# Second query block computed inside the key and value stage, one filling and one gate slot per key or value slot

## What was changed

"own" 11 leaves the stretch ahead of the kv slots and becomes the first filling among them. The filling is put in order 11, 12, 13, then the two halves of `w_proj_a`. Each kv slot from the fourth on is followed by one filling and one gate slot (two of each at slots 20, 36 and 52), where before some had two gate slots and no filling and the last ten no filling. Ten landing buffers are in use from the second kv block on, instead of from the twelfth slot of the first. Gate sums get a third buffer, gate rows 0 and 1 are spread into the bank TRN of the attention's scores, rows 2 and 3 into NAT after the last kv slot, and the waits and the banks of `proj_a` follow.

```diff
@@ weight_slots
-    slots += block("own", 10) + block("own", 11)
-    fill = block("own", 12) + block("proj_a", 0, HEADS) + block("proj_a", 1, HEADS) + block("own", 13)
+    slots += block("own", 10)
+    fill = block("own", 11) + block("own", 12) + block("own", 13) + block("proj_a", 0, HEADS) + block("proj_a", 1, HEADS)
     gates = [slot for c in range(4) for slot in block("gate", c)]
     for i, slot in enumerate(slot for b in range(4) for slot in block("kv", b)):
-        fills = 1 if i < 24 or 28 <= i < 36 or 38 <= i < 54 else 0
-        count = 2 if 24 <= i < 28 else 0 if i in (28, 29) or i >= 62 else 1
-        slots += [slot] + fill[:fills] + gates[:count]
-        del fill[:fills], gates[:count]
+        count = 0 if i < 3 else 2 if i in (20, 36, 52) else 1
+        slots += [slot] + fill[:count] + gates[:count]
+        del fill[:count], gates[:count]
...
-VALUES_FROM = AT["kv", 0, 11]
+VALUES_FROM = AT["kv", 1, 0]
...
-        gsum = [mrow[:, :], cz[:, :, :].rearrange("p k n -> p (k n)")]
-        SPREAD_AT = [PLACE[AT["kv", i // KT, i % KT]] for i in (27, 37, 56, 63)]
+        gsum = [mrow[:, :], cz[:, :, :].rearrange("p k n -> p (k n)"), con[:, 1:5, :].rearrange("p k n -> p (k n)")]
...
-        PROJ_A_BANK, PROJ_BANK = (NAT, NAT, NAT, 0), (2, 3)
+        SPREAD_AT = [V_AT[0] + 24, V_AT[0] + 30, V_AT[1] + 2, V_AT[1] + 6]
+        SPREAD_BANK = (TRN, TRN, NAT, NAT)
+        PROJ_A_BANK, PROJ_BANK = (NAT, NAT, 0, 1), (2, 3)
@@ gate_part, gate_add (VectorE)
-                total = gsum[c % 2]
+                total = gsum[c % 3]
                 if k == 0:
-                    if c >= 2:
-                        dve.wait_ge(s["gate_ps"], c - 1)
+                    if c >= 3:
+                        dve.wait_ge(s["gate_ps"], c - 2)
...
-                    dve.tensor_tensor(g, bank(NAT), g, ALU.add).then_inc(s["gate_sb"], 1)
+                    dve.tensor_tensor(g, bank(SPREAD_BANK[c]), g, ALU.add).then_inc(s["gate_sb"], 1)
...
-            steps += [(SPREAD_AT[c] + 5, gate_add(c)) for c in range(4)]
+            steps += [(SPREAD_AT[c] + 3, gate_add(c)) for c in range(4)]
@@ score, gate_spread (TensorE)
                     if h == 4:
                         pe.wait_ge(s["o_lo"], HEADS + 4)
+                        pe.wait_ge(s["gate_sb"], 2)
...
-                    if c < 2:
-                        pe.wait_ge(s["mrg_a"], c + 1)
+                    if c == 0:
+                        pe.wait_ge(s["o_lo"], HEADS + 4)
                     elif c == 2:
-                        pe.wait_ge(s["own_free"], 14)
+                        pe.wait_ge(s["mrg_a"], 2)
                     else:
                         pe.wait_ge(s["gate_sb"], c)
-                    mm(bank(NAT), ones[:, :], gsum[c % 2], start=True, stop=True).then_inc(s["gate_ps"], 1)
+                    mm(bank(SPREAD_BANK[c]), ones[:, :], gsum[c % 3], start=True, stop=True).then_inc(s["gate_ps"], 1)
@@ own, kv, proj_a (TensorE)
-                if k == 0 and b == 12:
+                if k == 0 and b == 11:
                     pe.wait_ge(s["u_sb"], HEADS)
-                if k == 0 and b == 13:
-                    pe.wait_ge(s["gate_sb"], 2)
+                if k == 0 and b > 11:
+                    pe.wait_ge(s["own_free"], b)
...
-                three(ps[:, 2 + b % 2 if b < 12 else NAT, :], Hh[:, k, OWN], Hl[:, k, OWN], n, k == 0, k == KT - 1).then_inc(s["used"], 1)
+                three(ps[:, 2 + b % 2 if b < 11 else NAT, :], Hh[:, k, OWN], Hl[:, k, OWN], n, k == 0, k == KT - 1).then_inc(s["used"], 1)
...
-                    pe.wait_ge(s["own_free"], 12)
+                    pe.wait_ge(s["own_free"], 11)
...
                 if k == 0 and j == 0:
-                    pe.wait_ge(s["own_free"], 13)
+                    pe.wait_ge(s["own_free"], 14)
                 if k == 0 and j == 1:
-                    pe.wait_ge(s["gate_sb"], 1)
-                if k == 0 and j == 2:
-                    pe.wait_ge(s["gate_sb"], 4)
-                if k == 0 and j == 3:
-                    kv_all_free(pe, 3)
+                    pe.wait_ge(s["mrg_a"], 1)
+                if k == 0 and j >= 2:
+                    pe.wait_ge(*kv_free(3, j - 2))
```

More of the change, by code:

```diff
@@ L733, in go @@
                 def go():
-                    z = ps[:, 2 + b % 2 if b < 12 else NAT, :]
+                    z = ps[:, 2 + b % 2 if b < 11 else NAT, :]
                     act.wait_ge(s["used"], USED[LAST_SLOT["own", b]])
@@ L1930, in own @@
                     pe.wait_ge(s["ada_row"], 8)
-                if k == 0 and 2 <= b < 12:
+                if k == 0 and 2 <= b < 11:
                     pe.wait_ge(s["own_free"], b - 1)
-                if k == 0 and b == 12:
+                if k == 0 and b == 11:
                     pe.wait_ge(s["u_sb"], HEADS)
-                if k == 0 and b == 13:
-                    pe.wait_ge(s["gate_sb"], 2)
+                if k == 0 and b > 11:
+                    pe.wait_ge(s["own_free"], b)
                 if b == 0:
                     h_ready(pe, k)
-                three(ps[:, 2 + b % 2 if b < 12 else NAT, :], Hh[:, k, OWN], Hl[:, k, OWN], n, k == 0, k == KT - 1).then_inc(s["used"], 1)
+                three(ps[:, 2 + b % 2 if b < 11 else NAT, :], Hh[:, k, OWN], Hl[:, k, OWN], n, k == 0, k == KT - 1).then_inc(s["used"], 1)
             def kv(n, b, k, t):
```

## The computation

```python
def layer(x, c, conv_buf, s0, k_cache, v_cache, p, prompt):
    mod = jax.nn.silu(c) @ ada_w + ada_b
    shift, scale, gate = jnp.split(mod, 3, axis=-1)
    h = rms_norm(x, norm_w) * (1 + scale[:, None, :]) + shift[:, None, :]
    z = h @ w_in
    (qkv_a, gate_a, b_a, a_a, q_b, k_b, v_b, gate_b, m_a, m_b) = jnp.split(z, _split_points(), axis=-1)
    o_a, new_buf, s_new = gdn_branch(qkv_a, gate_a, b_a, a_a, conv_buf, s0, conv_w,
                                     a_log, dt_bias, gdn_norm_w)
    q = rms_norm(q_b.reshape(Bsz, T, ATT_HEADS, ATT_HD), q_norm_w)
    k = rms_norm(k_b.reshape(Bsz, T, ATT_HEADS, ATT_HD), k_norm_w)
    v = v_b.reshape(Bsz, T, ATT_HEADS, ATT_HD)
    ...
    o_b = o_b.reshape(Bsz, T, ATT_W) * jax.nn.silu(gate_b)
    merged = jax.nn.sigmoid(m_a) * (o_a @ w_proj_a) + jax.nn.sigmoid(m_b) * (o_b @ w_proj_b)
    y = x + gate[:, None, :] * (merged @ w_out)
    return y, new_buf, s_new, k_new, v_new
```

## The kernel as it stood

| what | before |
|---|---|
| time, median of 3 runs | 1038.67 us (1035.1 to 1042.02) |
| time of the profiled execution | 1038.42 us |
| its span on the slowest core, core 5 | 1036.6 us |
| spans of the eight cores | 1020.9 to 1036.6 us |
| granted TensorE clock, mean of each core | 0.958 to 0.977 |
| TensorE matmuls busy | 928.7 us, 90% of the span |
| GpSimd busy | 559.8 us, 54% |
| VectorE busy | 545.9 us, 53% |
| ScalarE busy | 439.9 us, 42% |
| DMA moved | 200.98 MB, mean 194 GB/s |
| chain that ended last | PE 62%, DMA 15%, DVE 10%, POOL 6%, issue 3% |

### Its profile

How to read it: one execution, slowest core, us unless ns; L and a number is a source line. 1 busy time by engine, 2 the same in 40 slices (tenths; PEclk the granted TensorE clock), 3 DMA queues, 4 the chain that set the end, 5 groups by cost and what they waited for, 6 DMA issues and landing times.

```text
span 1036.6 us, 17106 instructions; the slowest of 8 cores (1020.9 to 1036.6 us)
## 1 busy us (share of the span) xinstructions
PE 928.7 (90%) x6436; PEld 677.0 (65%) x6436; DVE 545.9 (53%) x965; ACT 439.9 (42%) x955; POOL 559.8 (54%) x515
## 2 busy tenths in 40 slices
PE   1577788789999999999999998999888998898997
PEld 0122135667868787877878786678666887677764
DVE  1012354356664637455454637655874547546954
ACT  1222123534545454454545455633333333335743
POOL 2000236466757667576767767836763357634532
PEclk9989888889999999999999999999999999898999
DMA  8899984455655646555555646758788667888996
GB/s 228 256 311 279 305 252 102 105 143 120 153 128 130 170 123 173 147 148 137 150 148 132 175 120 192 225 169 250 223 190 268 182 198 246 220 225 247 274 299 213
DMA packets 145285, 200.98 MB, mean 194 GB/s; under 512 B 11293, under 2 KB 79126, under 8 KB 144564
## 3 DMA queue, kind: packets, MB, share of 16 engines
q1 hardware_dynamic: 136704, 184.59, 64.0%
q10 hardware_dynamic: 8052, 14.66, 4.8%
q0 software_dynamic: 448, 0.65, 0.6%
HBM read 197.20 MB, written 2.66 MB: 193 GB/s over the span
## 4 chain that ended last, share of the span: by engine, by line
PE 62%; DMA 15%; DVE 10%; POOL 6%; issue 3%; ACT 2%; SPq 0%; ACTq 0%; POOLq 0%; DVEq 0%
PE ps L1900 27%; PE ps L1924 15%; DMA wide_raw<-in_ada_w 10%; POOL wlo L608 3%; PE ps L1647 3%; PE ps L1893 3%; DMA raw<-in_w_in 3%; PE ps L1589 2%; PE ps L1919 2%; DVE wlo L608 1%; PE ps L1718 1%; PE ps L1705 1%; DMA late_raw<-in_w_out 1%; DVE xT L1380 1%; ACT whi L601 1%
## 5 line engine op out<-in xcount | busy, mean ns | idle before, releaser
L608 POOL TENSOR_TENSOR wlo<-raw,whi 128x512 fp32r<-128x512 f32 x190 | 261.2, 1384 | 182.0 <-ACT whi L601 181.7
L1900 PE MATMUL ps<-whi,H 128*128 128x512 f32 x876 | 324.3, 420 | 18.7 <-POOL wlo L608 10.6
L601 ACT ACTIVATE whi<-raw 128x512 fp32r<-128x512 f32 x279 | 171.7, 633 | 152.7 <-PE ps L1900 59.1
L1900 PEld LDWEIGHTS ps<-whi,H 128*128 128x128 f32 x876 | 167.4, 191 | 67.0 <-POOL wlo L608 16.4
L1900 PE MATMUL ps<-wlo,H 128*128 128x512 f32 x438 | 173.7, 397 | 0.0
L1924 PE MATMUL ps<-H,whi 128*128 128x512 f32 x352 | 120.5, 424 | 1.3 <-POOL wlo L608 1.3
L608 POOL TENSOR_TENSOR Ol<-raw,Oh 128x512 fp32r<-128x512 f32 x69 | 94.5, 1379 | 43.1 <-ACT Oh L601 42.8
L1893 PE MATMUL ps<-wide_raw,cz 128*32 128x512 f32 x256 | 71.6, 727 | 46.1 <-DMA wide_raw<-in_ada_w 44.8
L608 DVE TENSOR_TENSOR wlo<-raw,whi 128x512 fp32r<-128x512 f32 x89 | 79.7, 896 | 62.5 <-ACT whi L601 62.0
L1900 PEld LDWEIGHTS ps<-wlo,H 128*128 128x128 f32 x438 | 84.1, 192 | 16.8 <-issue 4.6
L1554 POOL TENSOR_TENSOR H<-xT,H 128x512 fp32r<-128x512 f32 x12 | 17.7, 1484 | 118.0 <-ACT H L905 118.0
(11 more groups left out here) (322 smaller groups left out, 1685.2 us busy)
## 6 DMA issues: line engine op xcount, KB each, us to landing
raw<-in_w_in SPq DMA_DIRECT2D x351, 256.0 KB, 3.8
wide_raw<-in_ada_w SPq DMA_DIRECT2D x64, 512.0 KB, 9.9
raw<-in_ada_w SPq DMA_DIRECT2D x43, 256.0 KB, 4.5
vB<-in_w_in SPq DMA_DIRECT2D x33, 256.0 KB, 4.5
late_raw<-in_w_out SPq DMA_DIRECT2D x32, 256.0 KB, 7.8
vB<-in_ada_w SPq DMA_DIRECT2D x21, 256.0 KB, 5.4
raw<-in_w_out SPq DMA_DIRECT2D x20, 256.0 KB, 7.3
late_raw<-in_w_proj_b SPq DMA_DIRECT2D x18, 256.0 KB, 6.1
```

Of the source, the lines that this page charges most:

```text
L601: act.activation(for_split(part(n, 0), n), for_split(landing(n), n), ACT.Copy).then_inc(s["hi"], 1)
L608: eng.tensor_tensor(for_split(part(n, 1), n), for_split(landing(n), n), for_split(part(n, 0), n).bitcast(F32), ALU.subtract).then_inc(s[se ...
L1900: ins = mm(out, x, part(n, low), start=first and m == 0, stop=final and m == 2)
```

## A guess before measuring

The prediction took TensorE to bound this part. About 3 us from moving own 11 and the shorter first wait, plus 3 from even gates, minus 2 at the end, made 4 us less: 1034.5 us, range 1024 to 1044.

## On the chip

Slower: a run takes 1.2% more time than it did.

The change made the kernel slower: 1053.69 us, median of 4 runs (1051.13 to 1054.96), against 1039.5 us, the median of four runs of the kernel before. The ratio is 1.012, 95% interval [1.0084, 1.0157]; the two medians lie 14.2 us apart, 1.4%, which is inside that interval. In the experiments the comparisons leave disturbed runs out, so a ratio can stand a little off that of the two medians; the profile of one experiment, called `quiet_end`, has four cores at a low clock, and its figures by stage are those of cores 4 to 7 alone.

A forecast was written before the change was run, and what follows sets the result against it.

The forecast's parts named there:

- TensorE bounds this part, so only its idle time can be won or lost: Whole changed part: TensorE bounds it and its matmuls stay the same in number, so only its idle time can change.
- Moving own 11 gives back 2 us of idle time: End of the heads, blocks 10 and 11: of 4.1 us lost, moving block 11 gives back about half, 2 us.
- The first kv slot's wait shrinks by 0.8 us, as one copy ends it instead of two: First kv slot: its 1.6 us wait for the last own block's ScalarE steps shrinks by some 0.8 us.
- Even gates save 3 us in the middle: Middle, stretch with two gate slots a kv slot: of 4.6 us lost there, even gates save about 3 us.
- The crowded end costs 2 us: Last ten kv slots: a filling on top of gates and early loads of the tail costs 2 us more.
- The strongest way to the other side: Last kv block: crowding starves TensorE for low parts and drops its clock, 10 us or more, for 1045 us.

The follow-up runs named there:

- quiet_end: The changed kernel with no filling behind the last ten kv slots, second fillings placed earlier, gate slots ending at kv slot 61; 1036.2 us, ratio 1.0019 to before.

## Looking back

### Why the prediction was wrong

The forecast was 4 us less, 1034.5 us; the kernel took 14.2 us more, 1053.69 against 1039.5. The main cause is the end of the kv stage. The new order puts a filling behind every kv slot up to the last, where before the last ten had none, and two behind kv slot 52; and the last gate slot follows the last kv slot. In what follows, the excess of a slot is its time beyond its weight matmuls at the full clock, in the mean of the cores. Kv slots 49 to 57, where keys are normalised, have 21.4 us of excess against 12.9. The last kv slot has 8.2 us against 6.2 before, and against 2.5 with the same new banks in the old order.

Four kernels with the new banks show it, by their ratio to the kernel before. With own 11 inside the stage, the change has 1.012 [1.0084, 1.0157]; with no filling behind the last ten kv slots and the gate slots ending two slots early it was 1.0019 [0.9985, 1.0052]. With own 11 put back ahead of the stage and the fillings still running to the end it was 1.0064 [1.003, 1.0099]; with the old order of all slots 0.9982 [0.9952, 1.0013]. So the end costs 1.0% in the one pair and 0.8% in the other, and in neither do the intervals meet. Own 11's place costs 0.4 to 0.6%, together with smaller differences in where second fillings and gate slots stand. There the intervals overlap, and the four ratios come from three sets of runs, so the size of that part is not settled.

Step by step:

- *TensorE bounds this part, so only its idle time can be won or lost.* This held for the matmuls, all of them there in the same number, but the clock was left out of the sum. From the first kv slot to `w_proj_b` a core spent 29.4 us at 1.2 GHz in the mean, 15.8 us before; the 13.6 us more cost up to half of that, 6.8 us, by estimate. A forecast in idle time alone sizes a row of short waits too low.
- *Moving own 11 gives back 2 us of idle time.* Ahead of the stage 4.4 us of excess went away, but kv slots 0 to 14 took 2.8 us more: the last head's small matmuls are tied to places, and 48 of them moved across (252 to 204 ahead of the stage, 33 to 81 in these slots). TensorE's own waits ahead of the stage hardly fell, from 4.5 to 4.3 us. Of the 1.6 us left, 3.2 us were lost again at slots 15 and 16, where TensorE now waits 2.4 us for ScalarE's copy of the first kv block, 0.1 before. Busy windows with TensorE at 18 of 20 did not mean that 2 us were free: the work that filled them had to go somewhere.
- *The first kv slot's wait shrinks by 0.8 us, as one copy ends it instead of two.* It did not: in the mean of the cores it is 2.0 us with either. The copy of 0.58 us is the last of a row: on core 3 ScalarE first makes three high parts and two steps of the last head, from 652.57 on, and the copy starts at 654.82.
- *Even gates save 3 us in the middle.* Slots 24 to 29, which before had two gate slots each or the spread behind them, have 3.4 us of excess against 7.0: this 3.6 us was right. It was overrun at kv slots 17 to 25, also a stretch where keys are normalised, which came out 3.0 us worse. The forecast did not look at the double at kv slot 20 (5.5 us against 1.3); but with the doubles moved away that slot kept 4.1 us and the stretch was 1.0 us worse than before, so the double is only part of it, and the rest is not explained.
- *The crowded end costs 2 us.* This is the step that failed most: from kv slot 49 to `w_proj_b` the excess grew from 26.7 to 38.4 us. The 2 us were sized from GpSimd's mean load (28.58 us busy of 40) as if work were added to a queue with room. What a filling meets there is order: GpSimd stands behind the load of the relative bias (7.24 us idle in one place), which itself takes 7.9 us instead of 5.0, and the low parts come after. Taking the seven fillings out of kv slots 50 to 55 brought the nine slots from 21.4 to 13.4 us; taking the gate slots out of them brought them to 15.0 us. The first of these two kernels had a ratio of 1.0072 [1.0041, 1.0104], the second 1.0125 [1.0092, 1.0157]. How much the bias load has to do with it is argued and not shown, for no run changed that load alone. With the gate slots moved it took 4.8 us and slot 54 lost 2.3 us instead of 5.5; but with no filling behind the last ten slots it took 7.6 us on one core and slot 54 lost 0.5.
- *The end of the stage was left out of the sum.* The last gate slot now follows the last kv slot, VectorE takes it behind its own evacuations, ScalarE's copy waits for it and TensorE for the copy, 6.2 us. The edit makes this readable in advance. With the gate slots ended early the excess of the last kv slot shrank by 4.8 us and 3.4 us of it came back as a wait for the bank that the last filling occupies, and the ratio was 1.0134, no better than that of the change.
- *The strongest way to the other side* named this mechanism, starved low parts and a low clock in the last kv block, at 10 us or more and 1045 us. It was the real one, though without the wait for the last gate slot. All ways to a slower kernel together got a chance of 0.14, and the time lies 8.7 us above even this one.

### What to carry to other kernels

Even spacing is not even load: in a stage whose side engines have stretches of their own work, put the extra slots where the trace shows no wait. Here seven second fillings in such a stretch cost 0.5 us, and seven in the stretch where keys are normalised cost 8.0 (21.4 to 13.4 us). When a stage's last items move later, follow who is waiting for the last of each kind (here the last gate slot and the last filling), for here both had to end early before the wait went: with the gate slots alone ended early 3.4 of 4.8 us came back, with both ended early the last kv slot had 2.5 us and the 16 slots behind it 6.8 (before the change 6.2 and 6.7). And price waits of TensorE with the clock that they bring down, not by their length alone.

### What was unexpected of the hardware

In the 6.2 us wait at the end of the stage (941.6 to 947.9) TensorE's clock on core 3 fell to 1.2 GHz, and it stayed there until 950.8, 6.8 us in all (944.0 to 950.8). Dips also came in the last stretch where keys are normalised, where no wait of TensorE for low parts was longer than 3.4 us on this core: the windows 885 to 890 and 900 to 905 have granted clocks of 0.66 and 0.80.

A load of 128 KB for the relative bias beside the weight stream landed 5.3 us after its issue in the median, in the kernel before, while the most frequent weight loads of 256 KB took 3.8 us (other groups of the same size 4.5 to 7.8). The slow one in kv slot 54 lost most of its time ahead of its first packet. After the change this packet began 3.7 us after the issue, with six weight loads issued in the 5 us ahead of it; in the kernel before it began after 1.4 us, with three.
